# Gate and up tiles with one 512-column matmul over adjacent high and low activations

## The chip, the cores and the metric

The kernel runs on one NeuronCore of a Trainium2 chip. The metric is the device time of one execution in microseconds, lower is better. TensorE (PE) multiplies, with weight loads (PEld) as instructions of their own; VectorE (DVE), ScalarE (ACT) and GpSimd (POOL) work beside it, and SyncE (SP) issues the weight transfers. All are separate queues that meet at semaphores.

## What is computed

The reference runs two transformer blocks on 256 tokens of width 1024. The first has attention, a Fourier mixer and 32 experts. The second, in which the change lies, has two layers, each with a gated feed-forward net before and after its mixer, so four feed-forward nets (D_FF = 2816):

```python
def swiglu(x, w_in, w_out):
    gate, up = jnp.split(x @ w_in, 2, axis=-1)
    return (jax.nn.silu(gate) * up) @ w_out

def second_block(x, ...):
    h = x
    for i in range(DEPTH_2):
        h = h + 0.5 * swiglu(rmsnorm(h, norm_g[i, 0]), ffn_w_in[i, 0], ffn_w_out[i, 0])
        hn = rmsnorm(h, norm_g[i, 1])
        ...
        h = h + y
        h = h + 0.5 * swiglu(rmsnorm(h, norm_g[i, 2]), ffn_w_in[i, 1], ffn_w_out[i, 1])
    return rmsnorm(h, final_g)
```

All of it is in float32. The kernel gets near that precision from the faster float32r matmuls by splitting each operand x into hi, x rounded to float32r, and lo = x - hi, and adding three products: w_hi·h_hi + w_hi·h_lo + w_lo·h_hi.

## The kernel before

Activations lie transposed: 1024 features on 128 partitions in 8 chunks (KT), 256 tokens (T) in columns. Weights come in units of 1 MB, which hold 256 output features (UW). A unit lands in one of four ring slots, ScalarE copies it to w_hi (`split_high`, L523), VectorE writes w_lo (`split_low`, L532), both three slots deep (SPLIT = 3). A slot of the ring is free when w_lo is written, a slot of w_hi and w_lo when TensorE has ended the unit that used it.

A feed-forward net (`swiglu` on each engine) has 11 chunks (FFC) of 256 hidden features. Each chunk has three units: gate, up and down. TensorE's order is gate(0), up(0), then for s = 1 to 10 the step gate(s), up(s), down(s-1), and last down(10). In this document a gate, up or down tile is the work of TensorE on one unit: 48 matmuls of 256 columns, of 128 x 128 weights. `project3` makes a gate or up tile with `triple` (L702, L703, L704), for each of 8 k and the two halves m; the very first gate tile of a net (`first_project3`, L721, L722, L735) takes all products with h_hi first, since h_lo arrives later. `down3` adds the down tile to acc, eight outputs of 256 columns, two in a bank.

PSUM has two tensors: acc (four banks, the sum of the down tiles) and wk (four banks). Gate(ch) goes to bank 2·(ch % 2) of wk and up(ch) to the bank behind it, so each has two buffers. With ch = 0 the sum of squares (`totals`, L805, L807) is made in wk bank 3 after up(0), from which ScalarE takes the root (`fold_root`, L1469) and VectorE the reciprocal (L2207).

What follows a gate and up tile: VectorE multiplies gate by rstd (`scaled`, L2219), ScalarE takes the sigmoid product (`silu`, L1678), VectorE multiplies by rstd (L2226) and by up (`hidden`, L2233), ScalarE copies hidden to hid_hi (`high`, L1682), GpSimd makes hid_lo (L1851); down(ch) reads both. The orders of the queues are written out by hand in each engine's `step`: ScalarE split, silu, split, high, split; VectorE scaled, split_low, hidden, split_low, split_low (with ch = 0 a split_low stands ahead of fold_root and scaled). Another split_low of the stage before precedes it.

Mixer A and B make some products with 512-column matmuls, the weights as moving operand (`wide_rows3`, L752, L753, L755).

Of the kernel before, what the change touches and what calls it, by code (L numbers as in the profile page):

```python
# [14 lines left out]
P = 128  # L15
D = 1024
KT = D // P
T = 256
# [138 lines left out]
def build(nc, x, c, ctx, c_ctx, w_ada, b_ada, g_mix_norm, g_ffn_norm, w_in, lambda_q1, lambda_k1,  # L157
# [5 lines left out]
    with stack:  # L163
# [18 lines left out]
        h_hi, h_lo = sb("h_hi", [P, KT, T], F32R), sb("h_lo", [P, KT, T], F32R)  # L182
# [102 lines left out]
        sil_scaled = sem("sil_scaled")  # L285
        w_hi_ready, w_lo_ready, h_hi_ready, h_lo_ready = (sem("w_hi_ready"), sem("w_lo_ready"), sem("h_hi_ready"),
# [211 lines left out]
        u_scaled_sb = nc.alloc_sbuf_tensor_at("u_scaled_sb", [P, 2, 2, T], F32, offset=hid_at)  # L498

# [188 lines left out]
        def _(pe):  # L688
# [30 lines left out]
            def high_terms(dst, w, x, first):  # L719

                mm(dst, w[0], x[0], start=first, stop=False, skip_group_check=True)  # L721
                return mm(dst, w[1], x[0], start=False, stop=False, skip_group_check=True)  # L722

# [442 lines left out]
            def swiglu(u0, c0, ch0, n, j_norm, before_last=None):  # L1166
                fresh = KT * (j_norm + 1)

                def gate_up(u, ch, i):
                    for j in range(2):  # L1170
                        v = split(u + j, i)
                        if j == 0:

                            if i is not None:
                                pe.wait_ge(hidden_ready, i * LOOP + (c0 + ch - 1))
                            elif ch >= 2:
                                pe.wait_ge(hidden_ready, c0 + ch - 1)
                        elif ch == 1 and i is None:
                            pe.wait_ge(std_ready, j_norm + 4)
                        o = wk[:, 2 * (ch % 2) + j, :]  # L1180
                        if ch == 0 and j == 0 and i is None:
                            last = first_project3(o, v, fresh)
                        else:
                            last = project3(o, v)
                        last.then_inc(unit_done, 1)
                        if ch == 0 and j == 1:
                            totals(j_norm, wk[:, 3, :])

                def down(u, ch, i):
                    v = split(u, i)  # L1190
                    n = ch0 + ch + 1
# [126 lines left out]
            def turn_wsp():  # L1318

                pe.wait_ge(wsp_masked, 1)  # L1320
                for gr in range(BGROUPS):
                    last = nc.tensor.transpose(wkf[:, 4 + gr // 2, (gr % 2) * P:(gr % 2 + 1) * P], wsp[:, gr, :], ident)
                last.then_inc(wsp_ps, 1)
# [69 lines left out]
        def _(act):  # L1393
# [154 lines left out]
            for pair in range(2):  # L1548
                b = bank()
                A(half(mixT[:, 4 + 2 * pair:6 + 2 * pair, :]), b, ACT.Copy)  # L1550
                A(half(h_hi[:, 4 + 2 * pair:6 + 2 * pair, :]), b, ACT.Copy).then_inc(grp_out, 1)
# [116 lines left out]
            def swiglu(u0, c0, n, j_norm):  # L1668
# [111 lines left out]
            A(wspT.rearrange("p g t -> p (g t)"), wk[:, 2:4, :].rearrange("p b n -> p (b n)"), ACT.Copy).then_inc(wsp_ready, 1)  # L1780
# [127 lines left out]
        def _(dve):  # L1908
# [304 lines left out]
            def swiglu(u0, c0, ch0, n, j_norm):  # L2213
                v0 = split_of(u0)

                def scaled(ch, i):
                    u = gate_unit(u0, ch)
                    dve.wait_ge(unit_done, u + 1 if i is None else i * (3 * LOOP) + (u + 1))
                    V.tensor_tensor(sil[:, ch % 2, :, :], wk[:, 2 * (ch % 2), :].rearrange("p (m t) -> p m t", m=2),  # L2219
                                    by_rstd(), ALU.mult).then_inc(gate_scaled, 1)  # L2220

                def hidden(ch, i):
# [4 lines left out]
                    dve.wait_ge(sil_scaled, at(c0 + ch + 1))  # L2227
# [5 lines left out]
                    V.tensor_tensor(hid[:, ch % 2, :, :], sil[:, ch % 2, :, :],  # L2233
                                    wk[:, 2 * (ch % 2) + 1, :].rearrange("p (m t) -> p m t", m=2),
                                    ALU.mult).then_inc(hidden_ready, 1)

                def step(ch, i):
                    v = v0 + (0 if ch == 0 else 3 * ch - 1)
                    if ch == 0:
                        split_low(v + SPLIT, i)  # L2240
                        fold_root(j_norm)
                        scaled(ch, i)
                    else:
                        scaled(ch, i)
# [258 lines left out]
```

## Time and profile before

| | us |
|---|---|
| median of 3 runs | 1905.55 |
| lowest and highest | 1904.69 and 1912.86 |
| the profiled execution | 1904.69 |
| its span | 1902.9 |
| PE busy (12648 matmuls) | 1821.3 (96%) |
| DVE busy | 841.6 (44%) |
| ACT busy | 655.2 (34%) |
| POOL busy | 167.6 (9%) |

The span is the time from the first to the last recorded instruction. Matmuls are pipelined, so the durations of neighbours overlap: the time that one costs is the distance from its start to the next one's start. The four feed-forward nets begin, by their first gate tile, at about 729, 1085, 1275 and 1697 us.

### The profile page before, as it was taken

What the parts mean: (1) busy time and instruction counts of PE and PEld (TensorE: products, weight loads), DVE (VectorE), ACT (ScalarE), POOL (GpSimd) and SP (SyncE); (2) the same over time, 40 slices, a digit from 0 to 9 for tenths busy, and PEclk for the clock granted to TensorE, in tenths of its full rate; (3) what the DMA queues carried; (4) which work ended last, traced back from release to release, by engine and by line L of the source; (5) the groups of instructions that cost most, each with busy time, mean ns of one, the idle gap of its engine ahead of it and who ended that gap; (6) DMA issues with size and microseconds to landing.
All of it is one profiled execution on the core that took longest, in us unless ns stands there. A gap on an engine that the chain in (4) does not pass through costs nothing.

```text
span 1902.9 us, 29716 instructions
## 1 busy us (share of the span) xinstructions
PE 1821.3 (96%) x12648; PEld 1514.0 (80%) x12648; DVE 841.6 (44%) x1032; ACT 655.2 (34%) x741; POOL 167.6 (9%) x83
## 2 busy tenths in 40 slices
PE   6997879999999998999999999999999998999998
PEld 4973744454554547999987899999999898999997
DVE  4325421111111107545676564566456655565544
ACT  3424210000000005343434543454344555354342
POOL 0110000000000000111000111111111000212110
PEclk8999889999999999999999999999999999999999
DMA  9329659999999995655544255555555554355550
GB/s 333 115 89 361 244 210 421 421 422 422 422 422 422 422 417 184 201 187 188 180 132 155 67 199 183 190 180 199 180 190 195 197 175 162 131 173 182 181 191 27
DMA packets 192163, 445.72 MB, mean 234 GB/s; under 512 B 9190, under 2 KB 140639, under 8 KB 164167
## 3 DMA queue, kind: packets, MB, share of 16 engines
q1 hardware_dynamic: 188736, 437.84, 62.5%
q10 hardware_dynamic: 2918, 4.46, 0.7%
q0 software_dynamic: 416, 2.09, 0.3%
q8 instruction: 71, 1.16, 0.3%
q14 instruction: 22, 0.17, 0.0%
HBM read 443.29 MB, written 1.06 MB: 234 GB/s over the span
## 4 chain that ended last, share of the span: by engine, by line
PE 92%; DVE 3%; ACT 2%; issue 1%; DMA 1%; ACTq 0%; POOL 0%; DVEq 0%
PE wk L1091 12%; PE wk L702 11%; PE wk L703 11%; PE wk L704 11%; PE acc L702 6%; PE acc L703 6%; PE acc L704 6%; PE wk L1111 6%; PE wk L1055 3%; PE acc L1071 3%; PE wk L752 2%; PE wk L753 2%; PE wk L755 1%; PE wk L780 1%; PE wk L788 1%
## 5 line engine op out<-in xcount | busy, mean ns | idle before, releaser
L532 DVE TENSOR_TENSOR w_lo<-ring,w_hi 128x2048 fp32r<-128x2048 f32 x197 | 452.1, 2298 | 372.5 <-ACT w_hi L523 372.3
L523 ACT ACTIVATE w_hi<-ring 128x2048 fp32r<-128x2048 f32 x198 | 377.4, 1908 | 498.4 <-PE wk L704 302.9
L702 PE MATMUL wk<-h_hi,w_hi 128*128 128x256 f32 x1752 | 499.6, 285 | 5.0 <-DVE h_lo L1964 5.0
L703 PE MATMUL wk<-h_lo,w_hi 128*128 128x256 f32 x1752 | 498.1, 284 | 0.0
L704 PE MATMUL wk<-h_hi,w_lo 128*128 128x256 f32 x1752 | 497.9, 284 | 0.0
L702 PEld LDWEIGHTS wk<-h_hi,w_hi 128*128 128x128 f32 x1752 | 338.9, 193 | 5.9 <-issue 5.8
L703 PEld LDWEIGHTS wk<-h_lo,w_hi 128*128 128x128 f32 x1752 | 338.8, 193 | 0.1
L704 PEld LDWEIGHTS wk<-h_hi,w_lo 128*128 128x128 f32 x1752 | 338.7, 193 | 0.0
L702 PE MATMUL acc<-hid_hi,w_hi 128*128 128x256 f32 x896 | 255.2, 285 | 2.5 <-POOL hid_lo L1851 2.5
L703 PE MATMUL acc<-hid_lo,w_hi 128*128 128x256 f32 x896 | 254.1, 284 | 0.0
L704 PE MATMUL acc<-hid_hi,w_lo 128*128 128x256 f32 x896 | 254.0, 284 | 0.0
L1851 POOL TENSOR_TENSOR hid_lo<-gated,hid_hi 128x512 fp32r<-128x512 f32 x44 | 125.0, 2841 | 1172.2 <-ACT hid_hi L1682 1172.2
L702 PEld LDWEIGHTS acc<-hid_hi,w_hi 128*128 128x128 f32 x896 | 172.6, 193 | 2.7 <-issue 2.7
L703 PEld LDWEIGHTS acc<-hid_lo,w_hi 128*128 128x128 f32 x896 | 172.7, 193 | 0.0
L704 PEld LDWEIGHTS acc<-hid_hi,w_lo 128*128 128x128 f32 x896 | 172.5, 193 | 0.0
L1091 PE MATMUL wk<-ring,arena 128*64 128x512 f32 x512 | 112.6, 592 | 0.8 <-ACT arena L1632 0.8
L1091 PE MATMUL wk<-ex_ring,arena 128*64 128x512 f32 x512 | 112.6, 592 | 0.0
L1632 ACT ACTIVATE arena<-wk 128x512 f32<-128x512 f32 x32 | 19.1, 597 | 266.9 <-PE wk L1055 266.9
L2137 DVE SCALAR_TENSOR_TENSOR arena<-wk,slot_gate,arena 128x512 f32<-128x512 f32 x16 | 12.0, 751 | 209.2 <-PE wk L1091 209.2
L1091 PEld LDWEIGHTS wk<-ring,arena 128*64 128x64 f32 x512 | 37.2, 137 | 72.9 <-issue 72.0
L1091 PEld LDWEIGHTS wk<-ex_ring,arena 128*64 128x64 f32 x512 | 37.3, 137 | 72.6 <-issue 72.6
L1055 PEld LDWEIGHTS wk<-arena,h 128*128 128x128 f32 x512 | 61.1, 196 | 15.4 <-issue 14.5
(342 smaller groups left out, 2063.9 us busy)
## 6 DMA issues: line engine op xcount, KB each, us to landing
ring<-in_ffn_w_in_dram SPq DMA_DIRECT2D x88, 1024.0 KB, 5.1
ring<-in_w_gate_dram SPq DMA_DIRECT2D x64, 1024.0 KB, 13.8
ex_ring<-in_w_up_dram SPq DMA_DIRECT2D x64, 1024.0 KB, 17.0
ring<-in_ffn_w_out_dram SPq DMA_DIRECT2D x44, 1024.0 KB, 4.8
ex_ring<-in_w_down_dram SPq DMA_DIRECT2D x32, 1024.0 KB, 13.5
arena<-in_w_down_dram SPq DMA_DIRECT2D x32, 1024.0 KB, 12.6
ring<-in_w_ada_dram SPq DMA_DIRECT2D x24, 1024.0 KB, 7.6
ring<-in_b_w_in_dram SPq DMA_DIRECT2D x24, 1024.0 KB, 5.2
```

The source lines that it names most:

```text
L523: nc.scalar.activation(w_hi[:, v % SPLIT, 0:n], ring[:, u % RING, 0:n], ACT.Copy).then_inc(w_hi_ready, 1)
L532: eng.tensor_tensor(w_lo[:, v % SPLIT, 0:n], ring[:, u % RING, 0:n], w_hi[:, v % SPLIT, 0:n].bitcast(F32), ALU.subtract).then_inc(w_lo_rea ...
L702: mm(dst, w[0], x[0], start=first, stop=False, skip_group_check=True)
L703: mm(dst, w[0], x[1], start=False, stop=False, skip_group_check=True)
L704: return mm(dst, w[1], x[0], start=False, stop=last, skip_group_check=True)
L752: mm(banks[t], h_hi[:, k, r], wh[:, j, :], start=k == 0, stop=False, skip_group_check=True)
L753: last = mm(banks[t], h_hi[:, k, r], wl[:, j, :], start=False, stop=False, skip_group_check=True)
L1055: last = mm(wk[:, 1, q * P:(q + 1) * P], h2[:, t, 4 * half + q, :], pick_at[:, t, :], start=(t == 0), stop=(t == TT - 1))
L1071: last = mm(acc[:, m, :], y_rows[:, m * P:(m + 1) * P], spread[:, p % 2, :], start=(p == 0 and m % 2 == 0), stop=True, skip_group_check=True)
L1091: last = mm(wk[own, s // 2, :], xg[:, p % 2, k, own], ex_slot(2 * s + j)[:, q * DE:(q + 1) * DE], start=(k == 0), stop=(k == KT - 1), skip ...
L1111: last = mm(wk[own, 2 + half, :], hidT[:, 2 * s + f, own], ex_slot(8 + 2 * s + j)[:, c:c + 512], start=(s == 0 and f == 0), stop=(s == 1 a ...
L1851: nc.gpsimd.tensor_tensor(dst, src, hi.bitcast(F32), ALU.subtract).then_inc(ready, 1)
```

## The change

h_hi and h_lo become the two halves of one tensor, `h_both` [P, KT, 2, T], so that for each k the 256 high and the 256 low columns are adjacent. A gate or up tile now takes two whole banks of wk, one for each m: gate banks 0 and 1, up banks 2 and 3, for every chunk. For each m and k one matmul of 512 columns makes w_hi·h_hi in the first half of the bank and w_hi·h_lo in the second, and one of 256 columns adds w_lo·h_hi to the second half (`halves_apart`). The first gate tile of each net keeps three matmuls of 256 columns (`first_halves_apart`). ScalarE copies the second halves to SBUF (`low_half`, into gate_low and up_low), and VectorE adds first half and copy (`summed`, and a new addition in `hidden`). Since a pair of banks has no second buffer, gate(ch) waits for gate_summed and up(ch) for up_summed of chunk ch-1. The sum of squares goes to bank 0 of acc, and the wait for its root moves from up(1) to down(0). The transposes ahead of the third net's last down tile (`turn_wsp`) go to banks 0 and 1.

```diff
-        h_hi, h_lo = sb("h_hi", [P, KT, T], F32R), sb("h_lo", [P, KT, T], F32R)
+        h_both = sb("h_both", [P, KT, 2, T], F32R)
+        h_hi, h_lo = h_both[:, :, 0, :], h_both[:, :, 1, :]
...
+            def halves_apart(banks, v):
+
+                wh, wl = halves(w_hi, v), halves(w_lo, v)
+                for m in range(2):
+                    f = slice(m * P, (m + 1) * P)
+                    for k in range(KT):
+                        mm(banks[:, m, :], wh[:, k, f], h_both[:, k, :, :], start=k == 0, stop=False,
+                           skip_group_check=True)
+                        last = mm(banks[:, m, T:2 * T], wl[:, k, f], h_hi[:, k, :], start=False, stop=k == KT - 1,
+                                  skip_group_check=True)
+                return last
...
                 def gate_up(u, ch, i):
                     for j in range(2):
                         v = split(u + j, i)
-                        if j == 0:
-
-                            if i is not None:
-                                pe.wait_ge(hidden_ready, i * LOOP + (c0 + ch - 1))
-                            elif ch >= 2:
-                                pe.wait_ge(hidden_ready, c0 + ch - 1)
-                        elif ch == 1 and i is None:
-                            pe.wait_ge(std_ready, j_norm + 4)
-                        o = wk[:, 2 * (ch % 2) + j, :]
+                        if ch:
+                            n = c0 + ch
+                            pe.wait_ge((gate_summed, up_summed)[j], n if i is None else i * LOOP + n)
+                        banks = wk[:, 2 * j:2 * j + 2, :]
                         if ch == 0 and j == 0 and i is None:
-                            last = first_project3(o, v, fresh)
+                            last = first_halves_apart(banks, v, fresh)
                         else:
-                            last = project3(o, v)
+                            last = halves_apart(banks, v)
                         last.then_inc(unit_done, 1)
                         if ch == 0 and j == 1:
-                            totals(j_norm, wk[:, 3, :])
+                            totals(j_norm, accf[:, 0:512])
 
                 def down(u, ch, i):
                     v = split(u, i)
+                    if ch == 0 and i is None:
+                        pe.wait_ge(std_ready, j_norm + 4)
...
+                def low_half(ch, i, up):
+                    n = c0 + ch
+                    u = gate_unit(u0, ch) + up
+                    act.wait_ge(unit_done, u + 1 if i is None else i * (3 * LOOP) + (u + 1))
+                    if ch:
+                        act.wait_ge((gate_summed, up_summed)[up], n if i is None else i * LOOP + n)
+                    A((gate_low, up_low)[up], wk[:, 2 * up:2 * up + 2, T:2 * T],
+                      ACT.Copy).then_inc((gate_copied, up_copied)[up], 1)
+
                 def step(ch, i):
 
                     v = v0 + (0 if ch == 0 else 3 * ch - 1)
+                    low_half(ch, i, 0)
                     split_high(v + SPLIT, i)
                     if ch == 0:
-                        fold_root(j_norm, wk[:, 3, :])
+                        fold_root(j_norm, accf[:, 0:512])
                     silu(ch, i)
+                    low_half(ch, i, 1)
                     split_high(v + 1 + SPLIT, i)
                     high(ch, i)
...
-                def scaled(ch, i):
+                def summed(ch, i):
                     u = gate_unit(u0, ch)
                     dve.wait_ge(unit_done, u + 1 if i is None else i * (3 * LOOP) + (u + 1))
...
+                    dve.wait_ge(gate_copied, c0 + ch + 1 if i is None else i * LOOP + (c0 + ch + 1))
+                    V.tensor_tensor(sil[:, ch % 2, :, :], wk[:, 0:2, 0:T], gate_low, ALU.add).then_inc(gate_summed, 1)
...
+                    V.tensor_tensor(hid[:, ch % 2, :, :], wk[:, 2:4, 0:T], up_low, ALU.add).then_inc(up_summed, 1)
```

Three places show how the instructions stand. First TensorE in the first net, where up(0) ends, the sum of squares is made and gate(1) begins. Before:

```order
L702 MATMUL wk<-h_hi,w_hi 128x256
L703 MATMUL wk<-h_lo,w_hi 128x256
L704 MATMUL wk<-h_hi,w_lo 128x256
L805 MATMUL wk<-con 128x256 [waits sum_ready]
L807 MATMUL wk<-con 128x256
L702 MATMUL wk<-h_hi,w_hi 128x256 [waits w_lo_ready]
L703 MATMUL wk<-h_lo,w_hi 128x256
L704 MATMUL wk<-h_hi,w_lo 128x256
```

And with the change, at the same place:

```order
L734 MATMUL wk<-h_both,w_hi 128x512
L736 MATMUL wk<-h_both,w_lo 128x256
L838 MATMUL acc<-con 128x256 [waits sum_ready]
L840 MATMUL acc<-con 128x256
L734 MATMUL wk<-h_both,w_hi 128x512 [waits gate_summed,w_lo_ready]
L736 MATMUL wk<-h_both,w_lo 128x256
L734 MATMUL wk<-h_both,w_hi 128x512
L736 MATMUL wk<-h_both,w_lo 128x256
```

Three matmuls have become two, and gate(1) waits for gate_summed besides its weights.

Next VectorE at the entry of the second net: the end of the sum of squares, two weight splits, and chunk 0. Before:

```order
L2180 TENSOR_TENSOR con<-scr 128x256 [waits dve_step]
L532 TENSOR_TENSOR w_lo<-ring,w_hi 128x2048 [waits w_hi_ready] x2
L2207 RECIPROCAL rstd<-std 128x256 [waits std_ready]
L2219 TENSOR_TENSOR gated<-wk,rstd 128x512 [waits unit_done,rstd_ready]
L2226 TENSOR_TENSOR gated<-gated,rstd 128x512 [waits silu_ready]
L2233 TENSOR_TENSOR gated<-gated,wk 128x512 [waits unit_done,sil_scaled]
L532 TENSOR_TENSOR w_lo<-ring,w_hi 128x2048 [waits w_hi_ready]
```

With the change (L2262 is the gate's sum, L2280 the up tile's):

```order
L2222 TENSOR_TENSOR con<-scr 128x256 [waits dve_step]
L536 TENSOR_TENSOR w_lo<-ring,w_hi 128x2048 [waits w_hi_ready] x2
L2262 TENSOR_TENSOR gated<-wk,gated 128x512 [waits gate_copied,unit_done]
L2249 RECIPROCAL rstd<-std 128x256 [waits std_ready]
L2266 TENSOR_TENSOR gated<-gated,rstd 128x512 [waits gate_summed,rstd_ready]
L2273 TENSOR_TENSOR gated<-gated,rstd 128x512 [waits silu_ready]
L2280 TENSOR_TENSOR gated<-wk,gated 128x512 [waits up_copied,unit_done]
L2283 TENSOR_TENSOR gated<-gated 128x512 [waits up_summed,sil_scaled]
L536 TENSOR_TENSOR w_lo<-ring,w_hi 128x2048 [waits w_hi_ready]
```

The gate's sum stands behind both splits and ahead of the reciprocal; the up tile's sum stands behind the second product with rstd.

Last ScalarE in the third net's last chunk (ch = 10), up to the copy of the transposes (L1780, L1822 with the change). Before:

```order
L523 ACTIVATE w_hi<-ring 128x2048 [waits weights_in1,unit_done]
L1678 ACTIVATE gated<-gated 128x512 [waits gate_scaled,hidden_ready]
L523 ACTIVATE w_hi<-ring 128x2048 [waits weights_in2,unit_done]
L1682 ACTIVATE hid_hi<-gated 128x512 [waits hidden_ready]
L523 ACTIVATE w_hi<-ring 128x2048 [waits weights_in3,unit_done]
```

With the change:

```order
L1721 ACTIVATE gated<-wk 128x512 [waits gate_summed,unit_done]
L527 ACTIVATE w_hi<-ring 128x2048 [waits weights_in1,unit_done]
L1709 ACTIVATE gated<-gated 128x512 [waits gate_scaled,hidden_ready]
L1721 ACTIVATE gated<-wk 128x512 [waits up_summed,unit_done]
L527 ACTIVATE w_hi<-ring 128x2048 [waits weights_in2,unit_done]
L1713 ACTIVATE hid_hi<-gated 128x512 [waits hidden_ready]
L527 ACTIVATE w_hi<-ring 128x2048 [waits weights_in3,unit_done]
```

Each chunk has two more copies, one ahead of its first weight split and one ahead of its second. The first two nets have the same order there.

## Rows read from the trace of the kernel before

**Rows 1.** The page, busy time and chain that ended last:

```profile
PE 1821.3 (96%) x12648; PEld 1514.0 (80%) x12648; DVE 841.6 (44%) x1032; ACT 655.2 (34%) x741; POOL 167.6 (9%) x83
...
PE 92%; DVE 3%; ACT 2%; issue 1%; DMA 1%; ACTq 0%; POOL 0%; DVEq 0%
```

**Rows 2.** Windows: stretch, us, busy time and count by engine, clock, DMA share, GB/s:

```profile
1110.00:1250.00 140.00, 140.00 (x1169) 140.00 (x1168) 72.63 (x49) 54.49 (x41) 24.55 (x9) 1.00 0.56 186
```

**Rows 3.** Timeline, third net, a gate tile begins: start, duration, engine, line, operation:

```profile
1304.03 0.28 PE L702 MATMUL wk<-h_hi,w_hi 128*128 128x256 f32 x1
...
1304.15 0.28 PE L703 MATMUL wk<-h_lo,w_hi 128*128 128x256 f32 x1
...
1304.27 0.28 PE L704 MATMUL wk<-h_hi,w_lo 128*128 128x256 f32 x1
```

**Rows 4.** Timeline of PE in mixer A, from 256 to 512 columns and on:

```profile
1005.44 0.28 PE L704 MATMUL wk<-h_hi,w_lo 128*128 128x256 f32 x1
1005.56 0.40 PE L752 MATMUL wk<-w_hi,h_hi 128*128 128x512 f32 x1
1005.79 0.40 PE L753 MATMUL wk<-w_lo,h_hi 128*128 128x512 f32 x1
...
1006.95 0.39 PE L752 MATMUL wk<-w_hi,h_hi 128*128 128x512 f32 x1
...
1027.12 0.39 PE L755 MATMUL wk<-w_hi,h_lo 128*128 128x512 f32 x1
```

**Rows 5.** Timeline in mixer B, from 512 to 256 columns:

```profile
1536.65 0.62 PE L1329 MATMUL wk<-bin_parts,std_parts 128*128 128x512 f32 x2
...
1536.88 0.19 PEld L702 LDWEIGHTS wk<-h_hi,w_hi 128*128 128x128 f32 x1
1537.11 0.28 PE L702 MATMUL wk<-h_hi,w_hi 128*128 128x256 f32 x1
...
1537.23 0.28 PE L703 MATMUL wk<-h_lo,w_hi 128*128 128x256 f32 x1
```

**Rows 6.** Groups by line: busy us, mean ns of one, idle before them:

```profile
L532 DVE TENSOR_TENSOR w_lo<-ring,w_hi 128x2048 fp32r<-128x2048 f32 x197 | 452.1, 2298 | 372.5 <-ACT w_hi L523 372.3
...
L523 ACT ACTIVATE w_hi<-ring 128x2048 fp32r<-128x2048 f32 x198 | 377.4, 1908 | 498.4 <-PE wk L704 302.9 <-PE acc L704 145.4 <-PE wk L755 35.5
...
L2219 DVE TENSOR_TENSOR gated<-wk,rstd 128x512 f32<-128x512 f32 x44 | 30.4, 692 | 52.9 <-PE wk L704 52.8
...
L1678 ACT ACTIVATE gated<-gated 128x512 f32<-128x512 f32 x44 | 27.3, 620 | 12.6 <-DVE gated L2219 12.6
...
L1632 ACT ACTIVATE arena<-wk 128x512 f32<-128x512 f32 x32 | 19.1, 597 | 266.9 <-PE wk L1055 266.9
```

**Rows 7.** Timeline, entries of the first, second and third net, DVE and PE:

```profile
741.62 4.49 DVE L532 TENSOR_TENSOR w_lo<-ring,w_hi 128x2048 fp32r<-128x2048 f32 x2
...
745.30 0.28 PE L703 MATMUL wk<-h_lo,w_hi 128*128 128x256 f32 x1
...
746.26 1.75 DVE L2207 RECIPROCAL rstd<-std 128x256 f32<-128x256 f32 x1 [0.15 <-ACT std L1469]
...
1091.02 4.49 DVE L532 TENSOR_TENSOR w_lo<-ring,w_hi 128x2048 fp32r<-128x2048 f32 x2
...
1096.18 0.28 PE L703 MATMUL wk<-h_lo,w_hi 128*128 128x256 f32 x1
...
1282.42 4.49 DVE L532 TENSOR_TENSOR w_lo<-ring,w_hi 128x2048 fp32r<-128x2048 f32 x2
...
1286.88 0.28 PE L703 MATMUL wk<-h_lo,w_hi 128*128 128x256 f32 x1
```

**Rows 8.** Timeline, exit of the first net, ACT, POOL and PE:

```profile
914.23 0.62 ACT L1682 ACTIVATE hid_hi<-gated 128x512 fp32r<-128x512 f32 x1
...
914.93 2.88 POOL L1851 TENSOR_TENSOR hid_lo<-gated,hid_hi 128x512 fp32r<-128x512 f32 x1 [14.40 <-ACT hid_hi L1682]
...
917.97 0.34 PE L702 MATMUL acc<-hid_hi,w_hi 128*128 128x256 f32 x1
```

More of the change, by code:

```diff
@@ L285, in build @@
         sil_scaled = sem("sil_scaled")
+        gate_summed, up_summed = sem("gate_summed"), sem("up_summed")
+        gate_copied, up_copied = sem("gate_copied"), sem("up_copied")
         w_hi_ready, w_lo_ready, h_hi_ready, h_lo_ready = (sem("w_hi_ready"), sem("w_lo_ready"), sem("h_hi_ready"),
@@ L498, in build @@
         u_scaled_sb = nc.alloc_sbuf_tensor_at("u_scaled_sb", [P, 2, 2, T], F32, offset=hid_at)
+        gate_low, up_low = (gated[:, 2048 + 512 * q:2560 + 512 * q].rearrange("p (m t) -> p m t", m=2) for q in range(2))
         def halves(hi, v, w=UW, rows=False):
@@ L722, in high_terms, with first_halves_apart @@
                 return mm(dst, w[1], x[0], start=False, stop=False, skip_group_check=True)
+            def halves_apart(banks, v):
[8 more added lines that the diff above has]
+                return last
+            def first_halves_apart(banks, v, fresh):
+                wh, wl = halves(w_hi, v), halves(w_lo, v)
+                for k in range(KT):
+                    pe.wait_ge(h_hi_ready, fresh + k + 1)
+                    for m in range(2):
+                        f = slice(m * P, (m + 1) * P)
+                        mm(banks[:, m, 0:T], wh[:, k, f], h_hi[:, k, :], start=k == 0, stop=False, skip_group_check=True)
+                        mm(banks[:, m, T:2 * T], wl[:, k, f], h_hi[:, k, :], start=False, stop=False,
+                           skip_group_check=True)
+                for k in range(KT):
+                    pe.wait_ge(h_lo_ready, fresh + k + 1)
+                    for m in range(2):
+                        last = mm(banks[:, m, T:2 * T], wh[:, k, m * P:(m + 1) * P], h_lo[:, k, :], start=False,
+                                  stop=k == KT - 1, skip_group_check=True)
+                return last
             def first_project3(dst, v, fresh):
@@ L1320, in turn_wsp @@
                 pe.wait_ge(wsp_masked, 1)
+                pe.wait_ge(gate_summed, C_F[2] + FFC)
                 for gr in range(BGROUPS):
-                    last = nc.tensor.transpose(wkf[:, 4 + gr // 2, (gr % 2) * P:(gr % 2 + 1) * P], wsp[:, gr, :], ident)
+                    last = nc.tensor.transpose(wkf[:, gr // 2, (gr % 2) * P:(gr % 2 + 1) * P], wsp[:, gr, :], ident)
                 last.then_inc(wsp_ps, 1)
@@ L1550, in _ @@
                 A(half(mixT[:, 4 + 2 * pair:6 + 2 * pair, :]), b, ACT.Copy)
-                A(half(h_hi[:, 4 + 2 * pair:6 + 2 * pair, :]), b, ACT.Copy).then_inc(grp_out, 1)
+                A(h_hi[:, 4 + 2 * pair:6 + 2 * pair, :], b.rearrange("p (k t) -> p k t", k=2), ACT.Copy).then_inc(grp_out, 1)
             def exps(s):
@@ L1779, in _ @@
             act.wait_ge(wsp_ps, 1)
-            A(wspT.rearrange("p g t -> p (g t)"), wk[:, 2:4, :].rearrange("p b n -> p (b n)"), ACT.Copy).then_inc(wsp_ready, 1)
+            A(wspT.rearrange("p g t -> p (g t)"), wk[:, 0:2, :].rearrange("p b n -> p (b n)"), ACT.Copy).then_inc(wsp_ready, 1)
             act.dma_start(binrow, b_b_in_2[:, BH:2 * BH].to_broadcast([P, BH])).then_inc(binrow_in, 16)
@@ L2240, in step @@
                         split_low(v + SPLIT, i)
+                        summed(ch, i)
                         fold_root(j_norm)
@@ L2243, in step @@
                     else:
+                        summed(ch, i)
                         scaled(ch, i)
```

13 lines of the change are left out of this document (8 added, 5 removed).

## The prediction, made before the changed kernel ran

> **What bounds the kernel now.** I read the page first. TensorE is busy for 96% of the span and holds 92% of the chain that ended last [rows 1], so the question is at which pace its matmuls follow one another and where they wait. The stretches come next. In the 140 us inside the second feed-forward net TensorE is busy for all 140 us, on 1169 matmuls, at a granted clock of 1.00, the 2.4 GHz level [rows 2]. The "mean ns" of a matmul (285) is no cost, since neighbours overlap; the cost is the step from one start to the next. In the order of time a gate tile's 256-column matmuls start at 1304.03, 1304.15, 1304.27: **0.120 us** each [rows 3], and 140 / 1169 gives the same. A step of the loop (a gate tile, an up tile, a down tile, 48 matmuls each) takes 144 x 0.120 = 17.28 us.
>
> For 512-column matmuls the trace has a stage of mixer A: from 1006.95 to 1027.12 they start 90 times, 89 steps in 20.17 us, **0.2266 us** each [rows 4]. Twice 0.120 is 0.240. The columns themselves take (226.6 - 120.0) = 106.7 ns per 256, and 13.3 ns per matmul is left over at either width. So the gain is one such 13.3 ns per merged pair, not half a matmul.
>
> Engines beside it: per step VectorE has three weight splits of 2.298 and three tensor operations of 0.69, together 9.0 us; ScalarE three splits of 1.908 and two activations of 0.62, together 7.0 us [rows 6]. Both are far under 17.28.
>
> **The merged matmuls.** Each gate or up tile goes from 16 triples of 256 columns (360 ns) to 16 pairs of 512 + 256 (226.7 + 120.0 = 346.7 ns). Four nets have 22 such tiles each, and the first gate tile of each keeps its three matmuls of 256: 84 x 16 = 1344 triples. 1344 x 13.3 ns = **17.9 us** less, all of it on TensorE, in a stretch where it never waits.
>
> No stage of before alternates the widths. Its price is bounded by the switches that do occur. 256 to 512: starts 1005.44 and 1005.56, one ordinary 0.12, and the 512 behind it takes its ordinary 0.23 [rows 4]. 512 to 256: the last 512-column matmul starts at 1536.88 (where the next weight load starts), the 256 at 1537.11, the next at 1537.23 [rows 5]: 0.23 and 0.12 again. Above: nothing in these rows supports more than 360, no gain. Below: if the 256's own 0.120 were set by its weight load, and a load behind a 512 ran ahead, the 256 could take half of 226.7 = 113.3, and at least the 106.7 of its bare columns: a pair of 340 or 333, 26.9 or 35.8 us in place of 17.9. I take 346.7, which both switches show.
>
> The Trainium skill (TensorE: Matmul & The Clock Gate, Back-to-back issue gap) speaks against the change: it gives a warm gap of N/2.4 + 2.5 ns for a matmul by itself, so 109 and 216 ns, and a merge that saves 2.5 ns; my estimate by that page is 1344 x 2.5 = 3.4 us. By its text a real load-and-matmul stream differs, and rows 3 and 4 show 120 and 226.6.
>
> **Added work in the loop.** Per step ScalarE gains two copies out of PSUM at about 0.60 (the nearest row is L1632, 597 ns), VectorE two additions at 0.69 (nearest L2219, one PSUM operand) [rows 6]. VectorE 10.3 us and ScalarE 8.2 us, against a new step of 2 x 16 x 0.3467 + 48 x 0.120 = 16.85 us. Their cost is nothing as long as the banks come free. Gate and up tiles now own one pair of banks each, without a second buffer, so a gate tile waits for the sum of the gate tile before. That sum is ready about 0.6 + 0.7 = 1.3 us after its matmuls (a little more for up, which queues behind the sigmoid product), while TensorE still has two other tiles, 11.3 us, to do. The weight split behind it was done 4.2 us after the gate tile ended (1.91 + 2.30) and is now done a copy later, 4.8; it is needed after 11.3. With that cover gone each microsecond of lateness would cost 40 us, but it takes 6.5 us of added delay to get there.
>
> **The entries of the nets.** Here the new wait shows. VectorE's queue has two weight splits, then the new sum, then the reciprocal. The second gate tile (ch 1) had its own bank before and waited for nothing; now it waits for that sum. Before, it starts 0.12 ahead of its second matmul. First net: second matmul 745.30, so start 745.18, and 0.21 earlier since the up tile is merged: 744.97. The sum: splits end at 741.62 + 4.49 = 746.11, plus 0.69 and 0.05 of handover (a sum of hops, an estimate) = 746.85. **1.9 us** of waiting. Second net: 1096.18 gives 1095.85 against 1091.02 + 4.49 + 0.74 = 1096.25: **0.4**. Third: 1286.88 gives 1286.55 against 1282.42 + 5.23 = 1287.65: **1.1** [rows 7]. The fourth stands as the second does: **0.4**. Sum 3.8 us. The next up tile waits for the sum of the first up tile, behind reciprocal 1.75, three products or activations (0.69 + 0.62 + 0.69) and the sum 0.69 [rows 6, 7]: 4.5 us plus hops after 746.85, while the gate tile takes 16 x 0.3467 = 5.55. No second wait, with about 0.8 to spare. The sum of squares moves to a bank of acc, which is free there, and the wait for its root moves to the first down tile: nothing.
>
> **The exits.** The last down tile comes right behind the last but one and needs the low half of hidden. After the last up tile ScalarE splits a weight tile, takes hidden's high half (914.23), GpSimd the low half (914.93 + 2.88 = 917.81), and the down tile starts at 917.97 [rows 8]: 0.15 of slack. The new copy of the up tile's low part sits ahead of that split and pushes the chain by about 0.6: a wait of **0.45 us**, in the first two nets. In the third, eight transposes stand between; in the fourth no split is left. 0.9 us.
>
> **Sum.** -17.9 + 3.8 + 0.9 = **-13.2 us**. The profiled run took 1904.69 us with a span of 1902.9, 1.8 us outside it. That makes a span of 1889.7 and 1891.5 for this run. The median of the runs is 1905.55, 0.9 above it: I predict **1892.3 us**, 0.7% less.
>
> **Rivals.**
> 1. *The merge saves nothing or next to it.* In a mixed stream each matmul could pay its own stationary change so that the pair stays near 360; then only the waits are left, +4.7: 1910. If the fixed part is the 2.5 ns of the quoted section, the gain is 3.4 and the time 1906.9. Against it: 226.6 and both switches. For it: no row of a sustained mix. Chance 0.06 for both, with a result within 0.5%.
> 2. *The waits at the edges are larger.* Each of the eight edges is a chain through three engines, with slack of 0.8 us or less in several places. If every entry costs 2 more, because the up tile's sum comes late too, the gain falls to 5: 1900.5, within 0.5%. Against it: the hops are measured. Chance 0.18 (all cases of a gain from 0 to 9.5 us).
> 3. *The pair is faster than the sum of its parts.* 340 or 333 ns: gain 22 to 31, time 1883 to 1874. For it: the load of the 256 has 226 ns to hide in. Against: 0.12 behind the 512 at 1537.11, since the steps 0.12 there are the ordinary ones. Chance 0.09.
> 4. *Slower: the loop loses its cover.* The place is the wait of the gate tile for the sum of the tile before, in each of 40 steps. If copy and sum, reading two banks while TensorE writes the others, were slowed so much that the bank came free more than 11.3 us after its tile, each further microsecond is 40 us of time; from 0.35 us per step the gain is gone, from 0.6 the kernel is over 0.5% slower. At 1 us: 1932. Against it: L2219 reads a bank beside a TensorE at full pace, in 0.69. Chance 0.03.
>
> **How the numbers follow.** The forecast has 0.64, with its own range from 1888 to 1896. The bound of 0.5%, about what a measurement of this kernel can tell, lies at 1896.0, only 3.7 us above the forecast. Rivals 1 and 2 end at 1896 to 1910, most of it below 1902; rival 3 at 1874 to 1883. The range 1883 to 1902 leaves out some 0.15. Faster by over 0.5%: 0.64 + 0.09 = 0.73; within 0.5%: 0.24; slower: 0.03.
>
> **What would show it.** In the changed profile the pair's starts should read 0.227 and 0.120 apart in the loop, and a step should take 16.85 us. PE in the middle of a net should have no idle time. Four waits of PE on VectorE's sum at the second gate tile, of 1.9, 0.4, 1.1, 0.4 us, and two on GpSimd's hid_lo of about 0.45. VectorE busy time should rise by 44 x 2 x 0.69 = 61 us and ScalarE's by 44 x 2 x 0.6 = 53 us, at no cost. Wrong would be: a pair at 340 or at 360; a wait in the loop; an entry of over 3 us.

## Result and profile after

| | before | changed |
|---|---|---|
| median of 20 runs each, us | 1905.5 (1902.46 to 1912.86) | 1900.62 (1897.59 to 1905.59) |
| ratio, 95% interval | | 0.9971 [0.9961, 0.9981] |
| profiled execution, us | 1904.69 | 1900.38 |
| its span, us | 1902.9 | 1898.6 |
| loop step, us | 17.28 | 17.07 (forecast 16.85) |
| second net, us | 178.98 | 176.92 |

The kernel is faster by 5.5 us (1905.5 x 0.0029; the interval says 3.6 to 7.4; the two medians differ by 4.9). The forecast was 13.2 us. The time lies inside the range of 1883 to 1902, but the gain is less than half of what was forecast. "Second net" is here and below the distance from the start of its first gate tile to the start of its last down tile but one: eleven gate, eleven up and nine down tiles, with the entry and without the exit.

The page of the changed kernel, busy time and chain (it answers to [rows 1]):

```profile
PE 1812.3 (95%) x11304; PEld 1441.9 (76%) x11304; DVE 900.8 (47%) x1120; ACT 698.2 (37%) x829; POOL 166.8 (9%) x83
...
PE 88%; DVE 6%; ACT 2%; issue 1%; DMA 1%; POOL 0%; ACTq 0%; DVEq 0%
```

There are 1344 matmuls fewer (12648 - 11304), VectorE has 59.2 us more work and ScalarE 43.0. The forecast said 61 and 53. The copies are there at the price forecast, as the group L1721 below shows; ScalarE's busy time grew by less than they sum to, since neighbours overlap in it (at 914.04 a copy of 0.60 begins, at 914.53 the split behind it; 43.0 / 88 is 0.49 us per copy). The same 140 us inside the second net as in [rows 2]:

```profile
1110.00:1250.00 140.00, 140.00 (x927) 127.99 (x926) 84.95 (x67) 63.23 (x58) 25.07 (x9) 1.00 0.57 188
```

TensorE is busy for all 140 us at the same clock, so nothing waits in the loop. The two matmuls of a pair and the added work, by line (busy us, mean ns of one, idle before):

```profile
L734 PE MATMUL wk<-h_both,w_hi 128*128 128x512 f32 x1344 | 476.4, 398 | 2.7 <-DVE gated L2262 2.4
...
L736 PE MATMUL wk<-h_both,w_lo 128*128 128x256 f32 x1344 | 377.4, 281 | 0.0
...
L1721 ACT ACTIVATE gated<-wk 128x512 f32<-128x512 f32 x88 | 52.4, 596 | 240.0 <-PE wk L736 234.3
```

```profile
L2280 DVE TENSOR_TENSOR gated<-wk,gated 128x512 f32<-128x512 f32 x44 | 30.4, 690 | 37.0 <-ACT gated L1721 37.0
L2262 DVE TENSOR_TENSOR gated<-wk,gated 128x512 f32<-128x512 f32 x44 | 30.4, 690 | 71.5 <-ACT gated L1721 71.5
```

L1721 is the copy (88 x 596 ns), L2262 and L2280 are the sums (690 ns): both as forecast. L734 and L736 are the 512- and the 256-column matmul. What a pair costs is read from starts. A gate tile of the second net, where the pairs begin at 1134.68 and, three pairs on, at 1135.74:

```profile
1134.68 0.40 PE L734 MATMUL wk<-h_both,w_hi 128*128 128x512 f32 x1
1134.91 0.28 PE L736 MATMUL wk<-h_both,w_lo 128*128 128x256 f32 x1
1135.03 0.40 PE L734 MATMUL wk<-h_both,w_hi 128*128 128x512 f32 x1
...
1135.74 0.40 PE L734 MATMUL wk<-h_both,w_hi 128*128 128x512 f32 x1
```

(1135.74 - 1134.68) / 3 = **0.3533 us**. The third net's gate tile of its second loop step:

```profile
1305.12 0.39 PE L734 MATMUL wk<-h_both,w_hi 128*128 128x512 f32 x1
...
1306.16 0.39 PE L734 MATMUL wk<-h_both,w_hi 128*128 128x512 f32 x1
```

(1306.16 - 1305.12) / 3 = **0.3467 us**, the forecast pace. So both paces occur, each held over a whole tile or more. The quick one is found in gate(1) and up(1) of the first, second and fourth net and in gate(2) and up(2) of the third: 8 tiles. The other 76 go at 353.3. The trace's start times, taken to the nanosecond, give 236 from a 512 to the 256 behind it and 117 from there to the next 512 in a slow tile, 230 and 117 in a quick one; so neither matmul takes what it takes among its own width (226.7 and 120.0). A whole loop step, from one gate tile's first matmul to the next one's, reads 1147.86 - 1130.79 = 17.07, and 32 x 0.3533 + 48 x 0.120 = 17.07:

```profile
1130.79 0.40 PE L734 MATMUL wk<-h_both,w_hi 128*128 128x512 f32 x1
...
1147.86 0.40 PE L734 MATMUL wk<-h_both,w_hi 128*128 128x512 f32 x1
```

The waits at the edges: entries of the first, second and third net (from the last sum-of-squares pair to the first 256 of gate(1)), and between them the exit of the first net, with GpSimd's hid_lo ahead of it:

```profile
746.88 0.59 PE L840 MATMUL acc<-con 128*128 128x256 f32 x2
749.07 0.47 PE L734 MATMUL wk<-h_both,w_hi 128*128 128x512 f32 x1 [1.60 <-DVE gated L2262]
749.38 0.28 PE L736 MATMUL wk<-h_both,w_lo 128*128 128x256 f32 x1
...
917.04 2.88 POOL L1893 TENSOR_TENSOR hid_lo<-gated,hid_hi 128x512 fp32r<-128x512 f32 x1 [14.19 <-ACT hid_hi L1713]
...
919.48 0.28 PE L708 MATMUL acc<-hid_hi,w_lo 128*128 128x256 f32 x1
920.06 0.36 PE L706 MATMUL acc<-hid_hi,w_hi 128*128 128x256 f32 x1 [0.30 <-POOL hid_lo L1893]
...
1096.07 0.59 PE L838 MATMUL acc<-con 128*128 128x256 f32 x2
1096.80 0.47 PE L734 MATMUL wk<-h_both,w_hi 128*128 128x512 f32 x1
1097.11 0.28 PE L736 MATMUL wk<-h_both,w_lo 128*128 128x256 f32 x1
...
1285.17 0.59 PE L838 MATMUL acc<-con 128*128 128x256 f32 x2
1286.59 0.47 PE L734 MATMUL wk<-h_both,w_hi 128*128 128x512 f32 x1 [0.83 <-DVE gated L2262]
1286.89 0.28 PE L736 MATMUL wk<-h_both,w_lo 128*128 128x256 f32 x1
```

Before, the same places read, first, second and third net:

```profile
744.75 0.59 PE L807 MATMUL wk<-con 128*128 128x256 f32 x2
745.00 0.47 PE L702 MATMUL wk<-h_hi,w_hi 128*128 128x256 f32 x1
...
1095.63 0.59 PE L805 MATMUL wk<-con 128*128 128x256 f32 x2
1095.87 0.47 PE L702 MATMUL wk<-h_hi,w_hi 128*128 128x256 f32 x1
...
1286.33 0.59 PE L805 MATMUL wk<-con 128*128 128x256 f32 x2
```

The stretch from the sum of squares to the second matmul of gate(1) took 0.55 us in each (745.30 less 744.75, 1096.18 less 1095.63, 1286.88 less 1286.33, with the second matmuls of [rows 7]). After, it takes 749.38 - 746.88 = 2.50, 1.04 and 1.72 us. Less the old 0.55 and less the 0.107 that a first matmul of 512 columns takes over one of 256, the new waits are 1.84, 0.38 and 1.06 us. The fourth net reads as the second (1706.03 to 1707.07). The exit shows 920.06 - 919.48 - 0.12 = 0.46, and the second net's the same. Forecast: 1.9, 0.4, 1.1, 0.4 and 0.45 twice. In sum 3.66 + 0.92 = **4.6 us**, forecast 4.7.

The whole account: 8 tiles x 16 x 13.3 ns = 1.7 us and 76 x 16 x 6.7 ns = 8.1 us saved, 4.6 lost, **-5.2 us**. The four nets, each measured as the second above, went from 182.87, 178.98, 179.13 and 178.98 to 182.27, 176.92, 177.75 and 176.92: -6.1, and with the two exits -5.2. The two ways of counting agree with each other and with the measured 5.5. The span of the profiled run fell by 4.3 only; the stages ahead of the nets took 2.2 us more in this execution (the first gate tile begins at 729.34 before and 731.57 after).

### The profile page after: what moved, and what is told of

Same layout as the page of the kernel before. It is cut to its first block, busy times and chain, and to the rows that moved or that the text cites. A ratio compares the mean times of both kernels' runs of the same rounds, so it can differ in the third digit from the quotient of the medians.

```text
span 1898.6 us, 27392 instructions
## 1 busy us (share of the span) xinstructions
PE 1812.3 (95%) x11304; PEld 1441.9 (76%) x11304; DVE 900.8 (47%) x1120; ACT 698.2 (37%) x829; POOL 166.8 (9%) x83
## 3 DMA queue, kind: packets, MB, share of 16 engines
q8 instruction: 65, 1.06, 0.2%
HBM read 443.29 MB, written 1.06 MB: 234 GB/s over the span
## 4 chain that ended last, share of the span: by engine, by line
PE 88%; DVE 6%; ACT 2%; issue 1%; DMA 1%; POOL 0%; ACTq 0%; DVEq 0%
PE wk L734 16%; PE wk L1124 12%; PE wk L736 8%; PE acc L706 6%; PE acc L707 6%; PE acc L708 6%; PE wk L1144 6%; PE wk L1088 3%; PE wk L706 3%; PE acc L1104 3%; PE wk L708 3%; PE wk L707 3%; PE wk L785 2%; PE wk L786 2%; DVE w_lo L536 1%
## 5 line engine op out<-in xcount | busy, mean ns | idle before, releaser
L734 PE MATMUL wk<-h_both,w_hi 128*128 128x512 f32 x1344 | 476.4, 398 | 2.7 <-DVE gated L2262 2.4
L736 PE MATMUL wk<-h_both,w_lo 128*128 128x256 f32 x1344 | 377.4, 281 | 0.0
L734 PEld LDWEIGHTS wk<-h_both,w_hi 128*128 128x128 f32 x1344 | 252.6, 188 | 64.3 <-DVE w_lo L536 3.2
L736 PEld LDWEIGHTS wk<-h_both,w_lo 128*128 128x128 f32 x1344 | 254.0, 189 | 0.0
L1721 ACT ACTIVATE gated<-wk 128x512 f32<-128x512 f32 x88 | 52.4, 596 | 240.0 <-PE wk L736 234.3
L706 PE MATMUL wk<-h_both,w_hi 128*128 128x256 f32 x408 | 118.1, 290 | 5.0 <-DVE h_both L2006 5.0
L707 PE MATMUL wk<-h_both,w_hi 128*128 128x256 f32 x408 | 117.2, 287 | 0.0
L708 PE MATMUL wk<-h_both,w_lo 128*128 128x256 f32 x408 | 117.1, 287 | 0.0
```

The source lines that it names most:

```text
L707: mm(dst, w[0], x[1], start=False, stop=False, skip_group_check=True)
L708: return mm(dst, w[1], x[0], start=False, stop=last, skip_group_check=True)
L734: mm(banks[:, m, :], wh[:, k, f], h_both[:, k, :, :], start=k == 0, stop=False, skip_group_check=True)
L736: last = mm(banks[:, m, T:2 * T], wl[:, k, f], h_hi[:, k, :], start=False, stop=k == KT - 1, skip_group_check=True)
```

## Experiments

The question was why a pair takes 353.3 ns where both switches in the trace of before had seemed to cost nothing, and whether the waits are priced rightly. All kernels are edits of the changed one. "A" stands for a 512-column matmul, "b" for a 256-column one.

**e1_unmerged** does all of the change but the merge.

```diff
-                        mm(banks[:, m, :], wh[:, k, f], h_both[:, k, :, :], start=k == 0, stop=False,
-                           skip_group_check=True)
+                        mm(banks[:, m, 0:T], wh[:, k, f], h_hi[:, k, :], start=k == 0, stop=False,
+                           skip_group_check=True)
+                        mm(banks[:, m, T:2 * T], wh[:, k, f], h_lo[:, k, :], start=False, stop=False,
+                           skip_group_check=True)
```

> The changed kernel with the 512-column matmul split again into two of 256 (first and second half of the bank), all else kept: two banks per tile, copies, sums, waits. It prices the new waits and work alone. Theory (pace): the missing gain is the pace of the merged pair, the waits are as forecast. Then a triple takes 360 ns, PE waits some 4.3 us at four entries and two exits, and the kernel is 4.3 us slower than before, 1909.8 (ratio 1.002). Rival (side work): the copies and sums cost something outside these waits; then 1915 or more.

Measured: 1911.24 us (12 runs), 1.0030 [1.0016, 1.0043] of the kernel before; step 17.28, second net 179.24. The loop is back at its old pace, with the copies and sums in it, as the count of matmuls in the 140 us shows (1169 as in [rows 2]):

```profile
1110.00:1250.00 140.00, 140.00 (x1169) 140.00 (x1168) 85.03 (x68) 63.88 (x58) 24.71 (x9) 1.00 0.56 188
```

So the added work costs nothing in the loop, and what the change costs apart from the merge is 5.7 us (3 to 8), against 4.6 counted in waits and 4.3 expected. The rival's 1915 or more is outside the interval. The mis-sized term is the merge.

**e2_grouped** makes a tile's 16 A first and then its 16 b, so that the widths change twice per tile and not 32 times.

```diff
                     for k in range(KT):
                         mm(banks[:, m, :], wh[:, k, f], h_both[:, k, :, :], start=k == 0, stop=False,
                            skip_group_check=True)
+                for m in range(2):
+                    f = slice(m * P, (m + 1) * P)
+                    for k in range(KT):
                         last = mm(banks[:, m, T:2 * T], wl[:, k, f], h_hi[:, k, :], start=False, stop=k == KT - 1,
                                   skip_group_check=True)
```

> In each gate and up tile first all sixteen 512-column matmuls, then all sixteen of 256. Theory W (a 512 right behind a 256 takes 233 ns, and settles to 227 after some six 512 in a row, as the first rows of mixer A's stage do): a tile takes 16 x 226.7 + 16 x 120 + about 0.03 = 5.58 us in place of 5.65, 84 tiles give 6 us, about 1894.5. Rival D (a matmul that adds to the columns which the one before it has just written pays 6.7 ns where the width changes): 5.55 us, 8 us, 1892.5. Rival S (the 512 takes 233 in these tiles whatever stands around it, for its bank or its operand): 5.65 us, no change, 1900.5.

Measured: 1894.06 us (6 runs), 0.9937 [0.9918, 0.9956]; step 16.89, second net 175.41. One gate tile and the up tile behind it:

```profile
1127.96 3.82 PE L734 MATMUL wk<-h_both,w_hi 128*128 128x512 f32 x16
1131.62 2.08 PE L739 MATMUL wk<-h_both,w_lo 128*128 128x256 f32 x16
...
1133.53 3.82 PE L734 MATMUL wk<-h_both,w_hi 128*128 128x512 f32 x16
```

The 16 A take 3.66 us, 228.8 ns each, the b 1.91, 119.4. The tile takes 5.57, 348 per pair. The order of the same matmuls is worth 6 us. S, which expects no change, falls: the extra depends on the order of the widths. W (5.58 us) and D (5.55) lie too close together for this run to choose by the tile; W's late first A, not D, accounts for 3.66 in place of 16 x 0.2267 = 3.63.

**e3_apart** keeps the widths alternating, but a b follows an A that belongs to the other m, so it writes another bank (theory D: the extra is a dependence of the 256 on the columns just written).

```diff
...
+                for k in range(KT):
+                    big(0, k)
+                    if k:
+                        small(1, k - 1)
+                    big(1, k)
+                    small(0, k)
+                return small(1, KT - 1)
```

Here `big(m, k)` is A and `small(m, k)` is b, with the operands of the changed kernel. A tile begins A A, ends b b and alternates in between.

> Widths still alternate, but each 256 follows a 512 of the other bank, so that no matmul adds to columns which the one before it has written. Theory W: pair still 353.3 ns, no change, 1900.5. Rival D: 346.7 ns, 8 us less, 1892.5. Rival S: 353.3, no change.

Measured: 1897.08 us (11 runs), 0.9952 [0.9935, 0.9968]; step 16.95, second net 175.99. Neither theory: in the steps of the loop the gate tile goes at the slow pace, the up tile behind it at the quick one.

```profile
1130.41 0.40 PE L733 MATMUL wk<-h_both,w_hi 128*128 128x512 f32 x1
...
1132.18 0.40 PE L733 MATMUL wk<-h_both,w_hi 128*128 128x512 f32 x1
...
1133.94 0.39 PE L733 MATMUL wk<-h_both,w_hi 128*128 128x512 f32 x1
...
1135.68 0.39 PE L733 MATMUL wk<-h_both,w_hi 128*128 128x512 f32 x1
```

Five pairs take 1.77 us (354) in the first and 1.74 (348) in the second. In the first step of the first, second and fourth net, behind the entry's wait, it is the other way round. Another bank does not make the extra go away, so D falls as the sole cause; and alternation alone does not force it.

**e4_all512** makes the b wide too, which adds the product w_lo·h_lo, computed by neither kernel. It tells whether a 512 takes 233.3 ns in these tiles whatever its neighbour (theory S).

```diff
-                        last = mm(banks[:, m, T:2 * T], wl[:, k, f], h_hi[:, k, :], start=False, stop=k == KT - 1,
-                                  skip_group_check=True)
+                        last = mm(banks[:, m, :], wl[:, k, f], h_both[:, k, :, :], start=False, stop=k == KT - 1,
+                                  skip_group_check=True)
```

> The 256-column matmul of the pair becomes one of 512 columns too (it adds w_lo x h_lo as well, which only refines the result), same banks and operands, no switch of width. Theory W: 226.7 ns each, pair 453.4, so 1344 x 0.100 = 134 us more, 2035. Rival S: 233.3 each, pair 466.7, 2052. Rival D: as W, since the widths do not change.

Measured in a single run: 2034.59 us, step 20.29. The starts of 13 wide matmuls:

```profile
1140.00 0.39 PE L734 MATMUL wk<-h_both,w_hi 128*128 128x512 f32 x1
...
1142.72 0.39 PE L734 MATMUL wk<-h_both,w_hi 128*128 128x512 f32 x1
```

2.72 us for 12 steps, 226.7 each. S falls: among their own width, the same 512s with the same operands and alternating weights cost what mixer A showed [rows 4].

**e5_two_two** orders A A b b.

```diff
...
+                    for k0 in range(0, KT, 2):
+                        for k in (k0, k0 + 1):
+                            mm(banks[:, m, :], wh[:, k, f], h_both[:, k, :, :], start=k == 0, stop=False,
+                               skip_group_check=True)
+                        for k in (k0, k0 + 1):
+                            last = mm(banks[:, m, T:2 * T], wl[:, k, f], h_hi[:, k, :], start=False,
+                                      stop=k == KT - 1, skip_group_check=True)
```

> The changed kernel with two 512-column matmuls, then their two of 256, and so on: half as many switches of width as in the pairs, eight times as many as with sixteen and sixteen. Theory W2 (each 512 right behind a 256 pays 6.7 ns, nothing else does): 350.0 ns per pair, a step of the loop 5.76 + 32 x 0.350 = 16.96 us in place of 17.07, 4.5 us less than the changed kernel, 1896. Theory F (what is paid is an entry of some 25 ns into each run of 512s longer than one, as the grouped tile with 5.57 us and mixer A's first rows look): 12 ns per pair, 359 and no gain over before's 360, so 1905 or more.

Measured: 1894.20 us (6 runs), 0.9932 [0.9909, 0.9956]; step 16.91, second net 175.52. A pair goes at (16.91 - 48 x 0.120) / 32 = 348.4 ns. Half as many switches leave a quarter of the extra (1.7 of 6.7 ns per pair), and not half as W2 says: the extra is not a fixed price of a switch. F's 359 ns and 1905 us fall too: a run of two A pays no entry of 25 ns.

**e8_two_ahead** begins each half tile with A A and then alternates (A A b A b ... A b b). It tests whether a tile keeps the pace that its start gives it (theory T), as the two paces of the changed kernel and of e3_apart suggest.

```diff
...
+                    big(0)
+                    for k in range(KT):
+                        if k < KT - 1:
+                            big(k + 1)
+                        last = small(k)
```

> Each half tile begins with two 512-column matmuls and then alternates as the changed kernel does (A0 A1 b0 A2 b1 ... A7 b6 b7, A wide, b narrow); the same matmuls, the same waits. Theory T (a tile keeps one of two paces for its whole length, set where it starts, and two wide matmuls in a row there let it take the quick one): the pair goes at 346.7 ns, the loop step falls from 17.07 to 16.85 to 16.87 us and the time from about 1900.6 by 84 x 16 x 6.7 ns less the tiles that are quick already, 8 us, to 1892.5 (0.993 of the kernel before). Theory W (a wide matmul right behind a narrow one pays 6.7 ns each time): 7 of 8 still do, the pair is 346.7 + 7/8 x 6.7 = 352.5, the step 32 x 0.3525 + 5.76 = 17.04, the time 1899.5 (0.997).

Measured: 1897.41 us (10 runs), 0.9964 [0.9951, 0.9976]; step 17.04, second net 176.83. The step is W's to 0.01 us (7 of 8 A pay); T, with two A as the start that gives the quick pace, falls. The interval, 1895.7 to 1900.4 us, holds W's 1899.5 and not T's 1892.5.

**e9_eights** makes eight A and then eight b.

```diff
...
+                    for k in range(KT):
+                        big(k)
+                    for k in range(KT):
+                        last = small(k)
```

> Each half tile makes its eight wide matmuls and then its eight narrow ones; the same matmuls and waits. Theory W (6.7 ns for each wide matmul right behind a narrow one, nothing after that): one in eight pays, the pair is 347.5 ns, the step 32 x 0.3475 + 5.76 = 16.88 us, the time about 1893. Theory R (behind a narrow matmul the first six wide ones are each some 5 ns late, as the six at 1005.56 to 1006.95 in the trace of the kernel before read): 6 x 5 = 30 ns for each eight, the pair is 350.4, the step 16.97, the time about 1896.5.

Measured: 1897.93 us (6 runs), 0.9960 [0.9945, 0.9974]; step 16.93, second net 175.80.

```profile
1134.87 2.00 PE L735 MATMUL wk<-h_both,w_hi 128*128 128x512 f32 x8
1136.71 1.12 PE L739 MATMUL wk<-h_both,w_lo 128*128 128x256 f32 x8
1137.67 2.00 PE L735 MATMUL wk<-h_both,w_hi 128*128 128x512 f32 x8
```

A group of eight A takes 1.84 us in place of 1.813, 27 ns extra, near R's 30 and four times W's 6.7. By the step the group and its eight b together pay 20 ns, so neither theory's step (16.88 and 16.97) is met: three times 6.7. A group of sixteen (e2) pays the same 20. So behind narrow matmuls several wide ones in a row are late, as the six of [rows 4] are; with two in a row (e5) a group pays 3.3 ns, half of 6.7.

| order in a tile | step, us | extra over 346.7 per pair, ns | extra per group of A, ns |
|---|---|---|---|
| A b (changed) | 17.066 | 6.7 | 6.7 |
| A A b A b ... b b (e8) | 17.040 | 5.8 | |
| A A b b (e5) | 16.906 | 1.7 | 3.3 |
| 8 A, 8 b (e9) | 16.934 | 2.5 | 20 |
| 16 A, 16 b (e2) | 16.894 | 1.3 | 20 |

(The step is the mean of eight, from the start of gate(2) to that of gate(10) in the second net, as 1250.25 - 1113.72 = 136.53 in the changed kernel. The extra is (step - 16.853) / 32, and that times the A in a group.)

**e6_no_waits** tests the price of the waits: at the entry the sum goes ahead of the second weight split, and in the last chunk hid_hi ahead of a split.

```diff
                     if ch == 0:
-                        split_low(v + SPLIT, i)
                         summed(ch, i)
+                        split_low(v + SPLIT, i)
...
-                    split_high(v + 1 + SPLIT, i)
-                    high(ch, i)
+                    if i is None and ch == n - 1:
+                        high(ch, i)
+                        split_high(v + 1 + SPLIT, i)
...
```

> The changed kernel with two edits of order: at the entries VectorE makes the gate's sum ahead of the second weight split, and in a net's last chunk ScalarE makes hid_hi ahead of the weight split. No work is added or taken away. My account of the waits (2.07, 0.49, 1.18, 0.49 us at the entries of which 0.76 were there before, 0.46 twice at the exits): all go, 4.4 us less than the changed kernel, 1896.1. Rival: the second gate tile then waits for the next thing behind, the up tile's sum, which comes late by what the split now delays; then 1 to 3 us stay. The pace of the pairs does not change (353.3), save that the tiles that ran at 346.7 behind a wait may fall back, 0.9 us.

Measured: 1899.47 us (12 runs), 0.9965 [0.9951, 0.9979]. The waits at the entries and exits are gone, but the first net has two others in their place, of up(1) for the up tile's sum, the thing that the rival named, and of gate(2) for its weights:

```profile
752.50 0.47 PE L734 MATMUL wk<-h_both,w_hi 128*128 128x512 f32 x1 [0.28 <-DVE gated L2284]
...
764.38 0.49 PE L734 MATMUL wk<-h_both,w_hi 128*128 128x512 f32 x1 [0.35 <-DVE w_lo L536]
```

They cost 752.50 - 751.94 - 0.12 = 0.44 and 0.51 us (0.63 - 0.12). And the quick tiles are gone with the waits, save one, up(1) of the first net: the second net shrinks by 0.16 us (176.75) where its wait was 0.38, and the third's second loop step, 16.85 in the changed kernel, is 17.07. Eight quick tiles were worth 8 x 16 x 6.7 ns = 0.86. The four nets together take 711.95 us against 713.85, with the exits 2.8 to 2.9 less, where 4.4 was expected. The median moved by 1.2; the intervals of the two kernels overlap, so the trace carries this reading and the median does not settle it.

**e7_grouped_no_waits** joins e2 and e6.

> Both at once: sixteen 512 then sixteen 256 per tile, and the two edits of order. A tile takes 5.57 us and nothing waits: 84 x (5.76 - 5.57) = 16.0 us less than before, 1889.5, ratio 0.9916. If the waits come back because the tiles are shorter, 1891 to 1893.

Measured: 1892.73 us (6 runs), 0.9920 [0.9900, 0.9941]; step 16.89, second net 174.95. The lowest time of all: 15.2 us under the kernel before and 8 (by the medians) to 10 (by the ratios) under the changed one. The forecast of 1889.5 held only if nothing waits; in the first net the two waits of e6_no_waits are back (at 755.32 and 767.21), the case for which 1891 to 1893 was expected. Its lead over e2 is within the intervals in the median, but the second net is shorter by 0.46.

## Why the prediction missed

**What bounds the kernel**: right. TensorE is busy all through the loop, before and after, and the gain is a fixed part per matmul, not half a matmul. The Trainium skill (TensorE: Matmul & The Clock Gate, Back-to-back issue gap) would, by the estimate made ahead of the runs, save 2.5 ns per merged pair. Measured are 6.7 (360 - 353.3) when the widths alternate and 12.1 (360 - 347.9) in e2_grouped, both between that and the 13.3 of the forecast.

**The merged matmuls**: here it failed. The step reads "I take 346.7, which both switches show", and the pair costs 353.3 in 76 of 84 tiles. The term is 9.8 us in place of 17.9; that is 8.1 us too much, and the gain is off by 7.7 (13.2 against 5.5). The mechanism was right, the price of an alternating pair was not. The switches were each read from one or two steps of rows with two decimals, in which 0.2267 and 0.2333 both show as 0.23. A hint stood in the same group: in [rows 4] six 512s lie between 1005.56 and 1006.95, right behind the narrow stage, and 1.39 / 6 = 0.2317, while the 89 that follow make 0.2266. I took the pace of the long run for the price behind a switch. The upper bound, 360 for the pair, did hold the truth, but the sum did not use it.

**Added work in the loop**: right. e1_unmerged has all of it at a step of 17.28. The price forecast for all waits, 4.7, is 4.6 in the trace and 5.7 (3 to 8) in e1_unmerged. It is near for each edge, but partly by luck.

**Entries**: the result is within 0.1 us each, the reading was not. The step says that gate(1) starts 0.12 ahead of its second matmul; the trace of before has 0.30 (745.00 and 745.30), and the same at the other nets. Put into the step's own arithmetic, the true starts give 2.06, 0.59, 1.29 and 0.59, 4.5 us in place of 3.8; measured are 3.66.

**Exits**: 0.46 for 0.45, by two readings that cancel. The copy pushes the chain by 0.49 and not 0.6, since the split behind it starts 0.49 after it. And the 0.15 was no slack to be used up: GpSimd ends at 919.92 (917.04 + 2.88) and the down tile, which now does wait, starts at 920.06, 0.14 later; before, the two stand 0.16 apart [rows 8].

**Rivals**: the measured gain lies in the band of rival 2, "all cases of a gain from 0 to 9.5 us", but not for its reason, since the waits sum to 4.6 us, no more than forecast. Rival 1 is half of what happened: the mixed stream does pay, though 6.7 ns and not all 13.3. Rival 3 (a faster pair) appeared nowhere; the quick tiles are at 346.7. Rival 4 did not come: in the 140 us of the second net TensorE never waits.

**What stays open**: what makes a tile quick. In the changed kernel six of the eight quick tiles are the first two behind an entry wait, and e6_no_waits, which removes the waits, has none in the second, third and fourth net. But a wait is neither enough nor needed. Gate(1) of the third net is slow behind its wait of 0.83 us (from 1287.01 to 1291.96 fourteen pairs, 353.6 each), while gate(2) and up(2) there are quick and follow a down tile without a gap. In e6_no_waits up(1) of the first net is quick behind one new wait (752.92 to 757.77, 346.4) and gate(2) slow behind the other (764.83 to 769.78, 353.6). And e3_apart has quick up tiles in the middle of the loop. Two A at the start are not it (e8_two_ahead). A description by a price per switch fits A b and e8 and fails for e5, e9 and e3. No run changed the load order or the gap alone, so the mechanism is not named.

## What to carry to other kernels

When a merge leaves a stream of two widths, price it by a stretch of many steps right behind a switch, divided by their count, and never by single steps at two decimals; then group equal widths before anything else, which here gave 6 us for nothing but an order of loops. A bank pair without a second buffer cost something here only at the entries and exits, where its reader's queue is long, so count the hops there. Take the start of the waiting instruction itself from the trace, and a copy's price as the distance to the next start in its queue: here two errors of 0.1 us and more cancelled. Removing such a wait may bring less than its length, since the next chain and the pace behind it move too.

## What had not been expected of the hardware

- The same two instructions with the same operands run at either of two paces, 346.7 and 353.3 ns per pair, held over a whole tile or more and with no wait recorded. The paces found, 120.0, 226.7, 346.7 and 353.3 ns, are 18, 34, 52 and 53 times 6.67 ns.
- GpSimd's hid_lo takes either about 1.3 or over 2.6 us, by what VectorE does beside it. In the trace of before, 43 of its 56 instructions of 128x512 overlap with a weight split of VectorE and take 2.61 to 2.89 us (2.88 in [rows 8], beside the split at 914.36). The 13 without a split beside them take 1.26 to 1.31; beside 11 of these VectorE does nothing. Every trace of this document shows the same two groups. e6_no_waits, which changes only orders, moves three of them from one group to the other, hid_lo at the exits of the first three nets. At the first exit VectorE sits idle for 2.50 us, until 917.24. Before, at the end of the fourth net; then POOL and DVE at the first exit in e6_no_waits:

```profile
1877.56 1.29 POOL L1851 TENSOR_TENSOR hid_lo<-gated,hid_hi 128x512 fp32r<-128x512 f32 x1 [13.29 <-ACT hid_hi L1682]
```

```profile
915.48 1.29 POOL L1897 TENSOR_TENSOR hid_lo<-gated,hid_hi 128x512 fp32r<-128x512 f32 x1 [14.15 <-ACT hid_hi L1713]
```

```profile
917.24 2.29 DVE L536 TENSOR_TENSOR w_lo<-ring,w_hi 128x2048 fp32r<-128x2048 f32 x1 [2.50 <-ACT w_hi L527]
```

The two that take 1.26 and 1.28 us run beside other VectorE work (L2449, L2453), so it is the weight split and not a busy VectorE as such that goes with the long time. What the two engines share is not shown by any run.
